# An expert-retrieval stage whose tile and head loops are written out straight on every engine

## The chip, the cores and the metric

The kernel runs on one NeuronCore of a Trainium2 chip. The metric is the device time of one execution in microseconds. The kernel before was timed in 3 runs.

## The reference

Two layers work on 256 context tokens and 512 latent tokens of width 1024. Layer 0 mixes the tokens with a gated recurrent block, layer 1 with grouped-query attention. Behind each mixer stands a product-key expert stage (PEER); layer 1 runs it on the latent tokens alone. Per token and head (8 heads) it scores 2 x 128 half keys, takes the best 16 of each half, the best 16 of their 256 sums, and fetches those experts' rows:

```python
q = (hc @ w_q).reshape(hc.shape[0], PEER_HEADS, 2, D_KEY_HALF)
s = jnp.einsum('chpd,pnd->chpn', q.astype(F32), sub_keys.astype(F32))
s1, i1 = lax.top_k(s[:, :, 0], PEER_TOPK)
s2, i2 = lax.top_k(s[:, :, 1], PEER_TOPK)
...
top_s, pos = lax.top_k(cand_s, PEER_TOPK)
idx = jnp.take_along_axis(cand_i, pos, axis=-1)
g = jax.nn.softmax(top_s, axis=-1)
u = jnp.take(u_tab, idx, axis=0)
act = jax.nn.gelu(jnp.einsum('chkd,cd->chk', u, hc).astype(F32), approximate=False)
w = (g * act).astype(hc.dtype)
return jnp.einsum('chk,chkd->cd', w, jnp.take(v_tab, idx, axis=0))
```

A row of u and v together is 2 x 1024 values in 32-bit floats, 8 KB. Everything is in 32-bit floats.

## The kernel before, in words

The program is a list of stages, with a barrier of all engines between them: `modulation`, `lru_mixer`, `post_mixer`, `peer` for layer 0, then `attn_mixer`, `post_mixer`, `peer` for layer 1. Tokens are held in tiles of 128. In `peer` there are T = 6 tiles in layer 0 (two context tiles, four latent ones) and T = 4 in layer 1. The work of one head of one tile is called a group here; a tile has 8 groups, a group has 16 expert rows per token, and a batch is two of these 16.

The engines share a group as follows. POOL (`block.gpsimd`, L1265 to L1279) issues 16 indirect DMAs per group; each gathers 128 rows of 8 KB, one per partition, into one of the 8 slots of `ring`. Ahead of each batch it waits until the matmuls have released the slots (`row_used`). DVE (`block.vector`) forms the dot product of each row with the tile's tokens (L1331), weighs a batch (L1337), and between the batches does the top-16 searches of group g + 2 (`route_half`, `route_pairs`, `route_experts`, `route_share`), which give POOL its indices. ACT (`block.scalar`) applies the gelu per batch (L1393), builds the diagonal weight matrices (L1400) and copies queries and scores of later groups. PE (`block.tensor`) multiplies a diagonal matrix by the v half of each slot into `acc` (L1526) and releases the slot; between the batches it makes the queries (L1481), their transpose (L1490) and the scores (L1500) of group g + 8, one tile ahead. At a tile's end DVE runs `post_norm` on `acc` (L1010 to L1023), with a square root on ACT (L1465). SP loads the tokens of a tile in two forms, `h2b` (L1259) and the transposed `h2Tb` (L1262), the latter for two tiles ahead.

The order on each engine is written by hand in nested hardware loops. The generator `tiles` opens one loop per stream (context or latent) whose body holds two tiles, tu = 0 and tu = 1, written out after each other. Within a tile, PE and DVE run `Fori(0, PH // 2)` (L1352 on DVE), 4 passes with two groups each; ACT runs 3 passes (L1459) and has the last pair written out behind them; POOL has one loop of N / 2 passes over all groups (N = 8 T, L1268). So DVE's program has six bodies of the loop over heads: two for the context tiles, two for the latent tiles of layer 0 (each runs for two tiles), two for layer 1 (each for two tiles). Numbers that a wait compares with are computed in registers in each pass.

```python
with eng.Fori(0, pairs) as i:
    for tu in range(2):
        yield cond, tu, i * 2 + (2 * first + tu), i + first
```

Since the bodies are the same in every pass, the last tile also does what the others do for the next: queries, scores and searches of groups that do not exist. For it `post_mixer` appends two tiles to `h2T`, copies of the first two (L1083, 1 MB, HBM to HBM), and SP loads them.

## Time and profile before

| what | value |
| --- | --- |
| median of 3 runs | 4725.01 us (4724.07 to 4738.03) |
| profiled execution, span from first to last instruction | 4724.7 us |
| PE busy | 3723.7 us (79%) |
| DVE busy | 3170.9 us (67%) |
| ACT busy | 1401.8 us (30%) |
| POOL busy | 1466.6 us (31%) |
| gathers (queue of POOL) | 1370.58 MB, 72.4% of 16 DMA engines' span |
| instruction fetch (its queue) | 1.18 MB, 0.1% |
| granted TensorE clock, mean | 0.917 |

The span is that of the profiled execution and is 0.3 us under the median of the timed runs. Times in the timeline count from the first instruction. PE is shown busy from a matmul's start to a modelled end, so its share is an upper figure. "Idle" in a row is the time in which the engine had nothing under way ahead of that instruction, and the name behind the arrow is what ended it; "issue" means that no semaphore event in the profile explains it. Layer 0's expert stage gathers from 665 to about 2845 us, layer 1's from 3253 to about 4705 us.

### The profile page before, as it was taken

What the parts mean: (1) busy time and instruction counts of PE and PEld (TensorE: products, weight loads), DVE (VectorE), ACT (ScalarE), POOL (GpSimd) and SP (SyncE); (2) the same over time, 40 slices, a digit from 0 to 9 for tenths busy, and PEclk for the clock granted to TensorE, in tenths of its full rate; (3) what the DMA queues carried; (4) which work ended last, traced back from release to release, by engine and by line L of the source; (5) the groups of instructions that cost most, each with busy time, mean ns of one, the idle gap of its engine ahead of it and who ended that gap; (6) DMA issues with size and microseconds to landing.
All of it is one profiled execution on the core that took longest, in us unless ns stands there. A gap on an engine that the chain in (4) does not pass through costs nothing. (4 is left out here: it accounts for less than half of the span.)

```text
span 4724.7 us, 44712 instructions
## 1 busy us (share of the span) xinstructions
PE 3723.7 (79%) x9752; PEld 1791.9 (38%) x9752; DVE 3170.9 (67%) x7285; ACT 1401.8 (30%) x3166; POOL 1466.6 (31%) x1382
## 2 busy tenths in 40 slices
PE   8899768877777877777887778886777886877787
PEld 1454343433333333333333334444333333333333
DVE  6588547776667777767777675634666776666777
ACT  0298212222222222222222222322222232222222
POOL 0011014433333434443433340001443443443343
PEclk9999889989888999988998999998998998999999
DMA  9433359999999998998998992116998998999998
GB/s 410 141 102 131 111 213 394 398 366 367 361 373 365 400 402 349 386 371 341 407 395 337 372 377 97 56 65 247 379 382 354 388 405 357 373 372 379 357 399 336
DMA packets 227827, 1513.52 MB, mean 320 GB/s; under 512 B 25076, under 2 KB 37700, under 8 KB 57028
## 3 DMA queue, kind: packets, MB, share of 16 engines
q0 software_dynamic: 191680, 1370.58, 72.4%
q1 hardware_dynamic: 33864, 135.29, 7.5%
q10 hardware_dynamic: 2112, 6.03, 0.4%
q14 instruction: 144, 1.18, 0.1%
q8 instruction: 27, 0.44, 0.0%
HBM read 1485.23 MB, written 28.67 MB: 320 GB/s over the span
## 5 line engine op out<-in xcount | busy, mean ns | idle before, releaser
L1526 PE MATMUL peer_acc<-peer_ring,peer_diag 128*128 128x512 f32 x5120 | 2493.0, 635 | 782.3 <-ACT peer_diag L1400 781.9
L1277 POOL DMA_INDIRECT peer_ring<-in_uv,peer_idx x1280 | 1413.1, 1104 | 2265.8 <-PE peer_acc L1526 1976.8
L1331 DVE SCALAR_TENSOR_TENSOR peer_product<-peer_ring,peer_h2b 128x1024 f32<-128x1024 f32 x1280 | 1562.0, 1241 | 616.4 <-DMA peer_ring<-in_uv,peer_idx 451.5
L1526 PEld LDWEIGHTS peer_acc<-peer_ring,peer_diag 128*128 128x128 f32 x5120 | 1005.0, 203 | 2060.5 <-issue 1060.7
L1393 ACT ACTIVATE peer_gelu<-peer_dots 128x2 f32<-128x2 f32 x640 | 130.5, 204 | 1854.4 <-DVE peer_product L1331 1854.2
L1400 ACT ACTIVATE peer_diag<-eye_sb,peer_weight 128x128 f32<-128x128 f32 x1280 | 443.8, 394 | 152.3 <-DVE peer_weight L1337 151.4
L1481 PE MATMUL peer_scorer<-peer_wq,peer_h2Tb 128*128 (+1 forms) x1536 | 368.4, 385 | 28.1 <-DMA peer_keys<-in_sub_keys 28.1
L1481 PEld LDWEIGHTS peer_scorer<-peer_wq,peer_h2Tb 128*128 128x128 f32 x1536 | 296.4, 194 | 141.1 <-issue 108.2
L1337 DVE TENSOR_TENSOR peer_weight<-peer_gelu,peer_share 128x2 f32<-128x2 f32 x640 | 103.2, 161 | 294.6 <-ACT peer_gelu L1393 294.6
L435 PE MATMUL lru_ps<-lru_hT,lru_wx 128*128 128x512 f32 (+1 forms) x640 | 212.7, 488 | 1.2 <-ACT lru_hT L325 1.2
L1100 PE MATMUL post_ps<-out_w,post_mt 128*128 128x512 f32 x368 | 164.1, 606 | 31.9 <-DMA post_mt<-mixed_scratch 31.9
L1331 DVE DVE_READ_ACCUMULATOR peer_product<-peer_ring,peer_h2b 128x1 f32 x1280 | 179.5, 140 | 10.8 <-issue 10.8
L1409 ACT COPY peer_q<-peer_scorer 128x256 f32<-128x256 f32 x96 | 35.7, 372 | 436.9 <-PE peer_scorer L1481 436.9
L435 PEld LDWEIGHTS lru_ps<-lru_hT,lru_wx 128*128 128x128 f32 x640 | 122.1, 191 | 80.7 <-issue 68.9
L1393 ACT ACT_TABLE_LOAD x110 | 141.1, 1283 | 2.0
L232 PE MATMUL mod_ps<-mod_w,mod_act 128*2 128x512 f32 x256 | 113.1, 600 | 14.8 <-DMA mod_w<-in_mod_w 14.8
L408 POOL DMA_DIRECT2D projected_scratch<-lru_h x20 | 11.6, 582 | 340.1 <-ACT lru_h L481 340.0
L1100 PEld LDWEIGHTS post_ps<-out_w,post_mt 128*128 128x128 f32 x368 | 71.1, 195 | 120.5 <-issue 120.5
L1170 DVE MAX8 peer_top<-peer_cand_rest 128x8 f32<-128x128 f32 (+1 forms) x252 | 85.6, 340 | 36.7
L448 PE MATMUL lru_ps<-lru_xc,lru_mods 96*80 96x512 f32 (+1 forms) x256 | 97.1, 526 | 13.2 <-DVE lru_xc L597 9.2
L1387 ACT ACT_TABLE_LOAD x82 | 105.2, 1283 | 1.4
L1010 DVE TENSOR_TENSOR post_r<-post_ps,post_rows 128x1024 f32<-128x1024 f32 x10 | 12.2, 1224 | 112.5 <-PE post_ps L1100 112.5
(175 smaller groups left out, 2763.2 us busy)
## 6 DMA issues: line engine op xcount, KB each, us to landing
mod_w<-in_mod_w SPq DMA_DIRECT2D x24, 2048.0 KB, 15.9
peer_ring<-in_uv,peer_idx POOLq DMA_INDIRECT x1280, 10.3
peer_wq<-in_peer_wq SPq DMA_DIRECT2D x16, 1024.0 KB, 13.4
lru_wx<-in_w_in SPq DMA_DIRECT2D x10, 1024.0 KB, 4.8
projected_scratch<-lru_h POOLq DMA_DIRECT2D x20, 384.0 KB, 2.6
peer_h2Tb<-h2T_scratch SPq DMA_DIRECT2D x14, 512.0 KB, 8.2
out_w<-in_lru_w_out SPq DMA_DIRECT2D x1, 5120.0 KB, 21.9
h_scratch<-post_h2b POOLq DMA_DIRECT2D x10, 512.0 KB, 2.9
```

The lines of the kernel that those rows point to most:

```text
L232: last = nc.tensor.matmul(psum[0:2, u, :], act[:, k, :], wbuf[u][:, k, :], start=k == 0, stop=k == KC - 1)
L435: last = nc.tensor.matmul(dst[:, at:at + n], wx[c % 2][:, k, part * P:(part + 1) * P], hT[:, k, at:at + n], start=k == 0, stop=k == KC - 1)
L448: last = nc.tensor.matmul(dst[0:LB, at:at + n], wg[:, b, d, part * LB:(part + 1) * LB], xc[b % 2][:, at:at + n], start=True, stop=True)
L1100: last = nc.tensor.matmul(ps[:, 2 * u + h, :], mt[u][:, k, :], wo[:, k, h * HALF:(h + 1) * HALF], start=k == 0, stop=k == CH - 1)
L1277: pool.indirect_dma_start(out=ring[:, k % RING, :], out_offset=None, in_=a["uv"], in_offset=bass.IndirectOffsetOnAxis(ap=idx[u][:, k:k + 1 ...
L1331: nc.vector.scalar_tensor_tensor(product[k % 2], ring[:, k % RING, 0:D], 1.0, h2b[tu][:], ALU.mult, ALU.mult, accum_out=dots[u][:, k:k + 1 ...
L1337: nc.vector.tensor_tensor(weight[u][:, part], gelu[u][:, part], share[u][:, part], ALU.mult).then_inc(weight_done, 1)
L1387: nc.scalar.activation(expo[u][:], top[2][:], ACT.Exp, bias=neg_max[:, u:u + 1], accum_out=total[:, u:u + 1]).then_inc(exp_done, 1)
L1393: nc.scalar.activation(gelu[u][:, part], dots[u][:, part], ACT.Gelu).then_inc(gelu_done, 1)
L1400: last = nc.scalar.mul(diag[:, k % RING, :], ident, weight[u][:, k:k + 1])
L1481: last = nc.tensor.matmul(q_bank[u], h2Tb[tu][:, k, :], head(k), start=k == 0, stop=k == KC - 1)
L1526: last = nc.tensor.matmul(acc[:, h, :], diag[:, k % RING, :], ring[:, k % RING, D + h * HALF:D + (h + 1) * HALF], start=False, stop=False)
```

## The change

All loops of `peer` become Python loops: each tile and each group is written out on PE, DVE, ACT, POOL and SP, wait values are constants, and there is no branch inside the stage. Work for groups beyond the last is left out: the loads of tiles T and T + 1, the queries, transposes and scores in the last tile, the searches and exponentials for the two groups past the end. With them the copy of 1 MB in `post_mixer` and its wait go. The gathers, the dot products, the matmuls, the ring of 8 slots and every data dependence stay as they are. Of the diff the following is left out: the `n >= 1` forms of three guards, the semaphore's name, and the size of `h2T`.

```diff
-                store_pair(0)
-
-                pool.dma_start(h2T[T:T + 2], h2T[0:2]).then_inc(wrap_out, 16)
-                with pool.Fori(0, T // 2 - 1) as i:
-                    store_pair(i + 1)
-                pool.wait_ge(wrap_out, 16)
+                with pool.Fori(0, T // 2) as i:
+                    store_pair(i)
...
-        def tiles(eng):
+        def tiles():
 
             for first, pairs, cond in streams:
-                with eng.Fori(0, pairs) as i:
-                    for tu in range(2):
-                        yield cond, tu, i * 2 + (2 * first + tu), i + first
+                for t in range(2 * first, 2 * (first + pairs)):
+                    yield cond, t % 2, t, t // 2
...
-                for cond, tu, t, _ in tiles(sp):
+                for cond, tu, t, _ in tiles():
 
                     sp.wait_ge(x_done, t + 1)
-                    sp.dma_start(h2b[tu][:], h2[ds(t, 1)].rearrange("t p d -> (t p) d")).then_inc(h2_in[tu], 16)
-
-                    sp.wait_ge(q_ps, t * PH + PH)
-                    sp.dma_start(h2Tb[tu][:], h2T[ds(t + 2, 1)].rearrange("t p k n -> (t p) k n")).then_inc(h2T_in[tu], 16)
-                for u in range(2):
-                    sp.wait_ge(h2T_in[u], (T // 2 + 1) * 16)
+                    sp.dma_start(h2b[tu][:], h2[t]).then_inc(h2_in[tu], 16)
+
+                    if t + 2 < T:
+                        sp.wait_ge(q_ps, t * PH + PH)
+                        sp.dma_start(h2Tb[tu][:], h2T[t + 2]).then_inc(h2T_in[tu], 16)
 
...
-                with pool.Fori(0, N // 2) as i:
-                    for u in range(2):
-                        pool.wait_ge(idx_done, i * 2 + (u + 1))
-                        for k in range(TOPK):
-                            if k % BATCH == 0:
-
-                                pool.wait_ge(row_used, i * (2 * TOPK) + (u * TOPK + k + BATCH))
-
-                                pool.sem_inc(slots_granted, 1)
-                            pool.indirect_dma_start(
-                                out=ring[:, k % RING, :], out_offset=None, in_=a["uv"],
-                                in_offset=bass.IndirectOffsetOnAxis(ap=idx[u][:, k:k + 1], axis=0)).then_inc(row_in[k % RING], 16)
+                for g in range(N):
+                    u = g % 2
+                    pool.wait_ge(idx_done, g + 1)
+                    for k in range(TOPK):
+                        if k % BATCH == 0:
+
+                            pool.wait_ge(row_used, g * TOPK + k + BATCH)
+
+                            pool.sem_inc(slots_granted, 1)
+                        pool.indirect_dma_start(
+                            out=ring[:, k % RING, :], out_offset=None, in_=a["uv"],
+                            in_offset=bass.IndirectOffsetOnAxis(ap=idx[u][:, k:k + 1], axis=0)).then_inc(row_in[k % RING], 16)
...
-                for cond, tu, t, pair in tiles(dve):
+                for cond, tu, t, pair in tiles():
                     dve.wait_ge(h2_in[tu], pair * 16 + 16)
                     hold()
-                    with dve.Fori(0, PH // 2) as i:
-                        for u in range(2):
-                            g = t * PH + i * 2 + u
-
-                            steps.base, steps.n = g * ROUTE_STEPS + 2 * ROUTE_STEPS + t * NORM_STEPS, 0
-                            for j in range(NJ):
-                                dot_batch(u, tu, g, j)
-                                weigh_batch(u, g, j)
-
-                                if j == 0:
-                                    dve.wait_ge(sc_ready, g + 3)
-                                    route_half(u, 0)
-                                elif j == NJ // 4:
-                                    route_half(u, 1)
-                                elif j == NJ // 2:
-                                    route_pairs(u, g + 2)
-                                elif j == NJ - 1:
-
-                                    route_experts(u)
+                    for g in range(t * PH, (t + 1) * PH):
+                        u, more = g % 2, g + 2 < N
+                        for j in range(NJ):
+                            dot_batch(u, tu, g, j)
+                            weigh_batch(u, g, j)
+
+                            if j == 0 and more:
+                                dve.wait_ge(sc_ready, g + 3)
+                                route_half(u, 0)
+                            elif j == NJ // 4 and more:
+                                route_half(u, 1)
+                            elif j == NJ // 2 and more:
+                                route_pairs(u, g + 2)
+                            elif j == NJ - 1 and more:
+
+                                route_experts(u)
+                        if more:
                             route_share(u, g + 2)
-                            assert steps.n == ROUTE_STEPS
-                        hold()
-                    steps.base, steps.n = (t + 1) * (PH * ROUTE_STEPS) + 2 * ROUTE_STEPS + t * NORM_STEPS, 0
                     dve.wait_ge(tile_ps, t + 1)
-                    xt = x[:, ds(t + x_first, 1), :].rearrange("p a d -> p (a d)")
+                    xt = x[:, t + x_first, :]
                     post_norm(nc, dve, steps, xt, acc[:].rearrange("p b n -> p (b n)"), g2[:, cond, :], product[0], stats,
                               mv, ln, (acc_read, t + 2), var_done, (root_done, t + 1)).then_inc(x_done, 1)
...
+                        if j == NJ // 4 and g + PH < N:
                             copy_q(u, g + PH)
-                        elif j == NJ // 2:
+                        elif j == NJ // 2 and g + PH < N:
                             copy_qT(g + PH)
-                        elif j == NJ // 2 + 1:
+                        elif j == NJ // 2 + 1 and g + 2 < N:
                             exponentials(u, g + 2)
-                        elif j == NJ * 3 // 4:
+                        elif j == NJ * 3 // 4 and g + PH < N:
 
                             act.wait_ge(sc_ready, g + 1)
-                            slot = sc[:, 2 * i + u, :] if last else sc[:, ds(i * 2 + u, 1), :].rearrange("p a n -> p (a n)")
-                            copy_scores(slot, g + PH)
...
-                for cond, tu, t, _ in tiles(act):
-                    with act.Fori(0, PH // 2 - 1) as i:
-                        for u in range(2):
-                            group(i, tu, t, u, False)
-                    for u in range(2):
-                        group(PH // 2 - 1, tu, t, u, True)
+                            copy_scores(sc[:, head, :], g + PH)
+
+                for cond, tu, t, _ in tiles():
+                    for g in range(t * PH, (t + 1) * PH):
+                        group(g)
...
+                for cond, tu, t, pair in tiles():
+                    if t + 1 < T:
+                        pe.wait_ge(h2T_in[1 - tu], pair * 16 + (16 + 16 * tu))
 
                     pe.wait_ge(acc_read, t + 1)
                     for h in range(2):
                         nc.tensor.matmul(acc[:, h, :], zero[:, 0:P], zero[:], start=True, stop=False)
-                    with pe.Fori(0, PH // 2) as i:
-                        for u in range(2):
-                            for j in range(NJ):
-                                pe.wait_ge(diag_done, t * (PH * NJ) + i * (2 * NJ) + (u * NJ + j + 1))
-                                for k in range(j * BATCH, (j + 1) * BATCH):
-                                    for h in range(2):
-                                        last = nc.tensor.matmul(acc[:, h, :], diag[:, k % RING, :],
-                                                                ring[:, k % RING, D + h * HALF:D + (h + 1) * HALF],
-                                                                start=False, stop=False)
-                                    last.then_inc(row_used, 1)
-
-                                n = t * PH + i * 2 + (u + PH)
-                                head = lambda k: wq[:, ds(i * 2 + u, 1), k, :].rearrange("p a n -> p (a n)")
-                                if j in (0, 1):
-                                    queries(1 - tu, u, head, n, range(j * KC // 2, (j + 1) * KC // 2))
-                                elif j == 3:
-                                    turn_queries(u, n)
-                                elif j == 5:
-                                    score(n)
+                    for g in range(t * PH, (t + 1) * PH):
+                        u, n = g % 2, g + PH
+                        for j in range(NJ):
+                            pe.wait_ge(diag_done, g * NJ + j + 1)
+                            for k in range(j * BATCH, (j + 1) * BATCH):
+                                for h in range(2):
+                                    last = nc.tensor.matmul(acc[:, h, :], diag[:, k % RING, :],
+                                                            ring[:, k % RING, D + h * HALF:D + (h + 1) * HALF],
+                                                            start=False, stop=False)
+                                last.then_inc(row_used, 1)
+                            if n >= N:
+                                continue
+                            if j in (0, 1):
+                                queries(1 - tu, u, lambda k: wq[:, g % PH, k, :], n, range(j * KC // 2, (j + 1) * KC // 2))
+                            elif j == 3:
+                                turn_queries(u, n)
+                            elif j == 5:
+                                score(n)
```

On DVE, in layer 0's first tile, the end of a pass over two groups, the kernel before (L1324 gives the shares of a group, L102 and L1352 are the counter and the loop, L1010 begins the tile's end):

```order
L1323 RECIPROCAL peer_inv<-peer_total 128x1
L102 REGISTER_ALU
L1324 TENSOR_SCALAR peer_share<-peer_expo,peer_inv 128x16
L102 REGISTER_ALU
L1352 REGISTER_ALU
L1352 COMPARE_AND_BRANCH
L1010 TENSOR_TENSOR peer_product<-peer_acc,peer_g 128x1024
```

The same place in the changed kernel (L1316 is the old L1324, L1323 the old L1331):

```order
L1315 RECIPROCAL peer_inv<-peer_total 128x1
L1316 TENSOR_SCALAR peer_share<-peer_expo,peer_inv 128x16
L1323 SCALAR_TENSOR_TENSOR peer_product,peer_dots<-peer_ring,peer_h2b 128x1024 x2
L1329 TENSOR_TENSOR peer_weight<-peer_gelu,peer_share 128x2
L1161 MAX peer_top<-peer_scb 128x8
L1163 MAX_INDEX peer_at<-peer_top,peer_scb 128x8
L1164 MATCH_REPLACE peer_cand_rest<-peer_top,peer_scb 128x128
L1166 MAX peer_top<-peer_cand_rest 128x8
```

The register operations and the branch between the last share and the next dot products are gone; what follows is the next instruction in memory. A pass over two groups had 208 such rows in the loop body; written out, two groups have 90 rows, or 106 where a doubled row counts as two.

On SP, layer 1's loads in the expert stage before (L1259 `h2b`, L1262 `h2Tb`; this body runs for each of two pairs of tiles):

```order
L1259 ISA
L1259 DMA peer_h2b<-h_scratch 128x1024
L1261 ISA
L1262 ISA
L1262 DMA peer_h2Tb<-h2T_scratch 128x1024
L1236 REGISTER_ALU
L1236 COMPARE_AND_BRANCH
```

And all of them in the changed kernel, written out (L1252 and L1256):

```order
L1252 DMA peer_h2b<-h_scratch 128x1024
L1256 DMA peer_h2Tb<-h2T_scratch 128x1024
L1252 DMA peer_h2b<-h_scratch 128x1024
L1256 DMA peer_h2Tb<-h2T_scratch 128x1024
L1252 DMA peer_h2b<-h_scratch 128x1024 x2
L1233 UNCONDITIONAL_BRANCH
```

Four tiles now have four loads of `h2b` and two of `h2Tb`, where the loops issued four of each.

## Rows read from the trace of the kernel before

**Rows 1.** Page, part 2: busy share of the DMA engines in 40 slices, in tenths.

```profile
DMA  9433359999999998998998992116998998999998
```

**Rows 2.** Page, part 5: issue of the gathers, and the dot product.

```profile
L1277 POOL DMA_INDIRECT peer_ring<-in_uv,peer_idx x1280 | 1413.1, 1104 | 2265.8 <-PE peer_acc L1526 1976.8
L1331 DVE SCALAR_TENSOR_TENSOR peer_product<-peer_ring,peer_h2b 128x1024 f32<-128x1024 f32 x1280 | 1562.0, 1241 | 616.4 <-DMA peer_ring<-in_uv,peer_idx 451.5
```

**Rows 3.** Windows, one for each tile of both expert stages.

```profile
core 0: us, PE busy (x) PEld busy (x) DVE busy (x) ACT busy (x) POOL busy (x), PEclk, DMA share, GB/s
665.35:1036.21 370.86, 302.06 (x793) 148.96 (x791) 255.37 (x665) 106.06 (x281) 146.24 (x134) 0.94 0.95 382
1036.21:1413.85 377.64, 282.25 (x692) 132.85 (x692) 254.09 (x636) 100.33 (x264) 133.75 (x128) 0.89 0.90 358
1413.85:1762.67 348.82, 279.58 (x692) 131.99 (x692) 253.62 (x635) 100.47 (x264) 139.92 (x128) 0.93 0.96 388
1762.67:2128.45 365.78, 277.12 (x692) 131.01 (x692) 253.79 (x635) 100.76 (x264) 150.30 (x128) 0.91 0.92 370
2128.45:2484.50 356.05, 280.19 (x692) 131.98 (x692) 253.43 (x635) 100.51 (x264) 137.08 (x128) 0.92 0.94 381
2484.50:2852.04 367.54, 279.41 (x692) 132.03 (x692) 253.37 (x636) 100.22 (x264) 135.71 (x122) 0.91 0.89 355
3252.59:3640.70 388.11, 303.22 (x794) 149.84 (x792) 255.03 (x664) 106.74 (x282) 148.88 (x134) 0.91 0.91 364
3640.70:3989.09 348.39, 276.59 (x692) 130.54 (x692) 253.03 (x635) 100.58 (x264) 143.26 (x128) 0.94 0.97 390
3989.09:4363.70 374.61, 282.18 (x692) 132.95 (x692) 252.95 (x635) 100.41 (x264) 143.36 (x128) 0.90 0.90 362
4363.70:4711.50 347.80, 277.25 (x692) 130.86 (x692) 253.36 (x635) 100.48 (x264) 134.64 (x122) 0.94 0.94 377
```

**Rows 4.** Timeline, DVE: one back edge of the loop over heads.

```profile
1129.36 0.23 DVE L1324 TENSOR_SCALAR peer_share<-peer_expo,peer_inv 128x16 f32<-128x16 f32 x1
1135.69 1.23 DVE L1331 SCALAR_TENSOR_TENSOR peer_product<-peer_ring,peer_h2b 128x1024 f32<-128x1024 f32 x1 [6.09 <-issue]
1140.71 0.08 DVE L1331 DVE_READ_ACCUMULATOR peer_product<-peer_ring,peer_h2b 128x1 f32 x1 [3.79 <-issue]
```

**Rows 5.** Timeline, POOL: the next gather after the same back edge.

```profile
1149.79 1.00 POOL L1277 DMA_INDIRECT peer_ring<-in_uv,peer_idx  x1 [16.52 <-PE peer_acc L1526]
```

**Rows 6.** Windows: saturated, behind a back edge, behind two tile ends (columns as Rows 3).

```profile
1120.00:1130.00 10.00, 7.38 (x19) 2.94 (x17) 6.76 (x20) 5.02 (x10) 4.68 (x4) 1.00 1.01 424
1142.00:1151.50 9.50, 8.09 (x19) 4.37 (x20) 7.93 (x26) 2.69 (x9) 1.41 (x2) 0.73 0.06 22
1427.00:1435.30 8.30, 8.01 (x19) 4.37 (x20) 7.19 (x22) 2.03 (x7) 1.61 (x2) 0.79 0.01 5
2141.50:2155.50 14.00, 7.98 (x19) 4.36 (x20) 10.18 (x28) 3.25 (x10) 1.59 (x2) 0.67 0.02 6
```

**Rows 7.** Waits of DVE, whole run: us in total, times, longest us.

```profile
DVE peer_product L1331 <- issue: 124.5, 21, 7.2
```

**Rows 8.** Waits of DVE, longest row of the stretch 1050 to 1130.

```profile
DVE peer_product L1331 <- DMA peer_ring<-in_uv,peer_idx: 10.9, 10, 1.8
```

**Rows 9.** Timeline, ACT and DVE, first instructions after two tile ends.

```profile
1772.06 1.23 DVE L1331 SCALAR_TENSOR_TENSOR peer_product<-peer_ring,peer_h2b 128x1024 f32<-128x1024 f32 x1 [0.65 <-DVE x_all L1023]
...
2139.06 1.28 ACT L1428 ACT_TABLE_LOAD   x1 [5.99 <-issue]
2143.76 1.23 DVE L1331 SCALAR_TENSOR_TENSOR peer_product<-peer_ring,peer_h2b 128x1024 f32<-128x1024 f32 x1 [6.58 <-issue]
```

**Rows 10.** Timeline, SP: the last transposed load of layer 0.

```profile
2456.16 0.33 SPq L1262 DMA_DIRECT2D peer_h2Tb<-h2T_scratch  x1
```

**Rows 11.** Timeline, DVE: first instruction of the end of layer 1's last tile.

```profile
4711.50 1.23 DVE L1010 TENSOR_TENSOR peer_product<-peer_acc,peer_g 128x1024 f32<-128x1024 f32 x1 [1.25 <-PE peer_acc L1540]
```

**Rows 12.** Timeline, POOL: the 1 MB copy in layer 1's post stage.

```profile
3196.25 0.52 POOL L1083 DMA_DIRECT2D h2T_scratch<-h2T_scratch  x1 [2.96 <-issue]
```

30 lines of the change are left out of this document (13 added, 17 removed).

## Prediction

> **What bounds the kernel now.** I read the views in this order: the 40 slices, the costliest groups, windows of one tile each, the timeline at one place, the waits.
>
> The slices show that the DMA engines are busy for nine tenths or more in most slices of the two expert stages [rows 1]. POOL issues 1280 gathers, 1104 ns each, and idles 1976.8 us for the matmuls to release slots; DVE's dot product idles 451.5 us for rows to land [rows 2]. So the stage is a circle, 8 slots going through transfer, dot product, weight and matmul. While it turns undisturbed, the transfer is the slow part: 424 GB/s at full busy share in the stretch 1120 to 1130 [rows 6]. A gather of 128 rows of 8 KB (1.05 MB) takes 2.47 us at that rate, a tile's 128 gathers 317 us.
>
> The tiles take longer, and unequally [rows 3]. The windows run from one tile's end to the next, so each holds one tile end. Three tiles take 348.82, 348.39 and 347.80 us; I call these clean, mean 348.3. Four others of the kind take 377.64, 365.78, 367.54 and 374.61, one takes 356.05, and the DMA share falls with the excess, from 0.96 or 0.97 to 0.89. PE and DVE are busy for the same time in both kinds, so the long tiles have idle time and no added work. The two first tiles begin with the first gather and compare only with each other: 370.86 and 388.11.
>
> Where it goes, the timeline shows. DVE ends a pass over two groups with the share at 1129.36; its next dot product starts at 1135.69 after 6.09 us for which no semaphore accounts, and one instruction later it stands still another 3.79 us [rows 4]. The next gather comes out only at 1149.79, after 16.52 us of waiting for the matmuls [rows 5], and from 1142.00 to 1151.50 the DMA share is 0.06 [rows 6]. **The ring hides next to none of it**: 9.9 us of standing on DVE are 9 us of idle DMA engines. Of such waits DVE's dot product has 21, 124.5 us in total [rows 7]. Taken tile by tile, 15 stand at the loop's back edges, three are second parts as above, three stand at tile ends. Five of the ten tiles have the 15, three each, one for each backward branch of 4 passes; the other five have none. In layer 0 it is always the second body of the pair, in layer 1 the first, so it hangs on where a body lies in memory and not on the work.
>
> **The change, part by part.**
>
> *Back edges on DVE.* They go. Price by difference against a clean tile [rows 3]: 377.64, 365.78, 367.54 and 374.61 less 348.3 give 29.3, 17.4, 19.2 and 26.3, sum 92.2. The first tile of layer 1 has three such waits, that of layer 0 none: 388.11 - 370.86 = 17.3. One wait costs 5.8 us (17.4 / 3) to 6.4 (19.2 / 3) where nothing else adds; I use 6.1.
>
> *Tile ends.* The outer loops jump too. Behind the end of 2128 ACT stands 5.99 us and DVE 6.58 us ahead of the new tile's first work, where at the clean end of 1772 DVE stands 0.65 [rows 9]; the idle DMA stretch is 14.0 us long and not 8.3 [rows 6]. The tile behind it has no other wait and takes 356.05, so 7.7 more than clean [rows 3]. This goes. Similar excess at the heads of the tiles of 377.64 and 374.61 is already in their terms. The 8.3 us of a clean end stay: post_norm on DVE is unchanged.
>
> *Loads past the end.* Four loads of 512 KB of `h2Tb` go, two per layer. The last one of layer 0 is issued at 2456.16, 28 us ahead of the tile's end [rows 10], so amid saturated gathers. At 424 GB/s each is 1.24 us of all DMA engines, 4.9 in total. Bounds: nothing, if it filled an idle moment; 4.9. I take the upper one, since the stretch is the one without idle.
>
> *Work past the end.* Queries, scores, copies and searches of groups that don't exist lie in the last tile, beside saturated gathers; that tile is already as short as a clean one (347.80) and ends on PE: DVE waits 1.25 us there for the last matmul although it still did the searches [rows 11]. Zero. The cover is that last batch of matmuls, and it is needed no longer once the searches are gone.
>
> *The 1 MB copy.* POOL issues it at 3196.25 [rows 12] and then waits for DVE's next tile anyway. Zero; if it held up a load of that stage, 2 x 2.5 us at the rate above, as a gain.
>
> *Register operations.* A pair of groups shrinks from 208 rows to 106 on DVE. In clean tiles they stand beside waits for rows. The bound on the gain is all idle DMA time of a clean tile besides its end: 4% of 348 is 14 us, less 8.3 is some 6, times 10 tiles 60. The bound below is zero, which I take: the dot product waits for DMA, not for its own sequencer. Half, 28, goes into the range.
>
> *New code on the other engines.* PE and POOL ran bodies without visible fetch waits and now meet each instruction once. Nearest rows: none in the first pass of a tile on DVE, whose longest wait over a whole pass, 1050 to 1130, is for rows [rows 8]; 5.99 us on ACT after a jump [rows 9]. I take zero.
>
> **Sum:** 92.2 + 17.3 + 7.7 + 4.9 = 122.1; 4724.7 - 122.1 = 4602.6. The span stands 0.3 us under the median of the runs, so I say 4603. A measurement of this kernel can tell about 0.3%, 14 us, from no change.
>
> **The rivals.**
>
> *A. Straight code starves DVE.* The second wait of 3.79 us came on straight code, one instruction behind the first [rows 4]: at this load a fetch takes some 4 to 6 us, and a program that is never run twice needs one for every stretch of it. If each of the 40 pairs of groups paid 6.1 us, it would be 244 us more: 4847, slower. From 20 paying pairs up (122 / 6.1) the change loses. Against it: the first pass in every tile is just such code, 208 rows long, and shows no wait of this kind [rows 8]; two groups now need half the rows for the same quarter of a tile's 348 us. Chance 0.05. The Trainium skill says in "Runtime: NRT & Kernel Launch", Instruction fetch mechanics, that instructions come in blocks fetched ahead in sequence, that the crossing is mostly hidden, and that a taken branch out of the two blocks held forces a fetch before work goes on; by that rule this rival comes to nothing, and the trace agrees on both counts (3.79 us right behind a branch, none over a straight pass).
>
> *B. Another engine pays instead.* PE, ACT or POOL stands once per tile for ACT's 6 us [rows 9], 10 x 6 = 60: 4663. For it: PE's body had no such wait at all and its code grows most. Against it: DVE went through its first passes unhindered with 635 busy instructions a tile, and ACT has 264 and POOL 128; PE alone has more, 692 [rows 3]. Chance 0.10.
>
> *C. The waits are not the branch's.* If what the profile calls "issue" at those places belongs to the two groups' hand-over and stays, only the loads go: 4720, the same. Against it: five tiles do the same hand-overs without it [rows 3]. Chance 0.04. The Trainium skill gives about 108 ns for a compare-and-branch in "Advanced Engine Details and Errata", Control Flow Timing; at that price alone DVE's 40 back edges would be 4.3 us, and the total 4715. The trace disagrees at these places: 6.09 us stand there, not 0.1.
>
> **How the numbers follow.** The forecast has 0.81. Its own range: down by the 28 us of register operations to 4575; up to 4629 if back edges count only 6.1 us each and the rest of the long tiles' excess stays (29.3 - 18.3 = 11, 26.3 - 18.3 = 8, and 7.7, 27 in all). To take in the nearer part of B I go to 4645. Faster by more than 0.3% are the forecast and B, 0.91; the same C, 0.04; slower A, 0.05.
>
> **What would show it.** Right: every tile but the first of a layer between 343 and 350 us, DMA share 0.96; no wait "issue" over 2 us ahead of DVE's dot product or ACT's first work of a tile; POOL's waits over 12 us only at tile ends, 9 or 10 of them; PE, DVE and ACT busy slightly less by the work left out; two loads of `h2Tb` fewer in each layer. Wrong: DVE or PE rows with "issue" waits of 4 us or more inside tiles, at places that move on by the same number of instructions each time (A or B); waits as before at every second group (C); or clean tiles and yet a time above 4645, with the gathers' rate under 424 GB/s.

## The result and the profile after

| | before | after |
|---|---|---|
| median, us | 4726.45 (4 runs) | 4541.77 (4 runs, 4532.24 to 4546.40) |
| profiled execution, us | 4725.01 | 4540.16, span 4538.5 |
| ratio to before | | 0.9600, 95% interval 0.9583 to 0.9618 |

The change saves 185 us where 122 were forecast; the time lies below the range, which began at 4575. The page of the changed kernel, parts 1, 2, 3 and 5:

```profile
PE 3655.6 (81%) x9400; PEld 1721.9 (38%) x9400; DVE 3139.6 (69%) x7133; ACT 1307.0 (29%) x3048; POOL 1525.1 (34%) x1380
...
DMA  9433248999999999999999992115999999999998
...
q0 software_dynamic: 191616, 1368.48, 74.4%
...
q8 instruction: 70, 1.15, 0.1%
q14 instruction: 124, 1.02, 0.1%
...
L1510 PE MATMUL peer_acc<-peer_ring,peer_diag 128*128 128x512 f32 x5120 | 2478.6, 633 | 663.6 <-ACT peer_diag L1387 663.2
L1269 POOL DMA_INDIRECT peer_ring<-in_uv,peer_idx x1280 | 1472.7, 1151 | 2014.7 <-PE peer_acc L1510 1604.1
L1323 DVE SCALAR_TENSOR_TENSOR peer_product<-peer_ring,peer_h2b 128x1024 f32<-128x1024 f32 x1280 | 1567.2, 1240 | 520.9 <-DMA peer_ring<-in_uv,peer_idx 507.0
```

Nearly all the eights that stood among the nines of the expert stages [rows 1] are gone. POOL waits 373 us less for the matmuls to release slots, 1604.1 against 1976.8 [rows 2]. Of the dot product's 520.9 us of idle time 507.0 are now waits for rows in flight. The waits of DVE, whole run (us in total, times, longest):

```profile
DVE peer_product L1323 <- DMA peer_ring<-in_uv,peer_idx: 507.0, 551, 2.2
DVE peer_weight L1329 <- ACT peer_gelu L1380: 257.1, 640, 16.3
```

No "issue" wait of DVE in the expert stages is longer than 0.8 us, where 21 of them held 124.5 us [rows 7]. At a tile's end DVE goes on 0.33 us after `post_norm` (timeline of DVE):

```profile
1033.53 1.22 DVE L1023 TENSOR_TENSOR x_all<-peer_product,peer_ln 128x1024 f32<-128x1024 f32 x1
1035.08 1.23 DVE L1323 SCALAR_TENSOR_TENSOR peer_product<-peer_ring,peer_h2b 128x1024 f32<-128x1024 f32 x1 [0.33 <-DVE x_all L1023]
```

The windows, one per tile, answer to [rows 3]:

```profile
core 0: us, PE busy (x) PEld busy (x) DVE busy (x) ACT busy (x) POOL busy (x), PEclk, DMA share, GB/s
668.51:1026.14 357.63, 296.41 (x794) 147.07 (x792) 255.59 (x665) 99.99 (x277) 156.40 (x134) 0.96 0.97 395
1026.14:1368.42 342.28, 279.44 (x692) 131.78 (x692) 254.20 (x635) 93.76 (x259) 143.12 (x128) 0.93 0.98 398
1368.42:1716.77 348.35, 281.97 (x692) 132.71 (x692) 254.19 (x635) 93.80 (x259) 144.85 (x128) 0.93 0.97 388
1716.77:2061.24 344.47, 282.02 (x692) 132.67 (x692) 253.05 (x635) 93.81 (x259) 146.92 (x128) 0.93 0.97 391
2061.24:2405.55 344.31, 277.87 (x692) 131.15 (x692) 254.00 (x635) 93.80 (x259) 148.77 (x128) 0.94 0.97 393
2405.55:2739.93 334.38, 249.38 (x516) 98.52 (x516) 236.14 (x559) 79.74 (x225) 141.47 (x122) 0.94 0.95 390
3140.26:3501.85 361.59, 297.85 (x794) 147.52 (x792) 255.41 (x664) 99.69 (x277) 154.60 (x134) 0.96 0.96 390
3501.85:3845.85 344.00, 274.97 (x692) 129.90 (x692) 253.27 (x636) 93.64 (x259) 147.17 (x128) 0.95 0.98 395
3845.85:4191.93 346.08, 281.14 (x692) 132.16 (x692) 254.33 (x636) 94.01 (x259) 148.03 (x128) 0.93 0.97 390
4191.93:4525.73 333.80, 247.84 (x516) 98.58 (x516) 236.40 (x559) 79.82 (x225) 141.33 (x122) 0.94 0.95 393
```

The forecast had every tile but the first of a layer at clean length, 348.3, and no further gain. Five of these six stand at 342 to 346, 2 to 6 us under it, and the last tile of each layer, which lost its work past the end, at 334, 14 us under it. The two first tiles are 13.2 and 26.5 us shorter; of these 0 and 17.3 were forecast.

### The profile page after: what moved, and what is told of

Read it like the earlier page. It is cut to its first block and busy times, and to the rows that moved or that the text cites. A ratio compares the mean times of both kernels' runs of the same rounds, so it can differ in the third digit from the quotient of the medians.

```text
span 4538.5 us, 36568 instructions
## 1 busy us (share of the span) xinstructions
PE 3655.6 (81%) x9400; PEld 1721.9 (38%) x9400; DVE 3139.6 (69%) x7133; ACT 1307.0 (29%) x3048; POOL 1525.1 (34%) x1380
## 3 DMA queue, kind: packets, MB, share of 16 engines
q8 instruction: 70, 1.15, 0.1%
## 5 line engine op out<-in xcount | busy, mean ns | idle before, releaser
L1269 POOL DMA_INDIRECT peer_ring<-in_uv,peer_idx x1280 | 1472.7, 1151 | 2014.7 <-PE peer_acc L1510 1604.1
L1323 DVE SCALAR_TENSOR_TENSOR peer_product<-peer_ring,peer_h2b 128x1024 f32<-128x1024 f32 x1280 | 1567.2, 1240 | 520.9 <-DMA peer_ring<-in_uv,peer_idx 507.0
L1464 PE MATMUL peer_scorer<-peer_wq,peer_h2Tb 128*128 128x256 f32 x1280 | 308.0, 387 | 27.8 <-DMA peer_keys<-in_sub_keys 27.8
L1464 PEld LDWEIGHTS peer_scorer<-peer_wq,peer_h2Tb 128*128 128x128 f32 x1280 | 247.8, 195 | 120.3 <-issue 92.4
L1323 DVE DVE_READ_ACCUMULATOR peer_product<-peer_ring,peer_h2b 128x1 f32 x1280 | 180.6, 141 | 0.0
L1010 DVE TENSOR_TENSOR post_r<-post_ps,post_rows 128x1024 f32<-128x1024 f32 x10 | 12.2, 1224 | 113.2 <-PE post_ps L1096 113.2
```

What stands on the lines that cost most here:

```text
L1269: pool.indirect_dma_start(out=ring[:, k % RING, :], out_offset=None, in_=a["uv"], in_offset=bass.IndirectOffsetOnAxis(ap=idx[u][:, k:k + 1 ...
L1323: nc.vector.scalar_tensor_tensor(product[k % 2], ring[:, k % RING, 0:D], 1.0, h2b[tu][:], ALU.mult, ALU.mult, accum_out=dots[u][:, k:k + 1 ...
L1464: last = nc.tensor.matmul(q_bank[u], h2Tb[tu][:, k, :], head(k), start=k == 0, stop=k == KC - 1)
```

## Experiments

Each kernel was timed beside runs of the kernel before on the same chip, whose median lay between 4726 and 4735 in all comparisons. So kernels are set against each other by their ratios to it; 0.001 is 4.7 us.

**1. DVE alone written out.** The kernel before; on DVE the two loops become Python loops.

```diff
-                for cond, tu, t, pair in tiles(dve):
+                for cond, tu, t, pair in straight():
...
-                    with dve.Fori(0, PH // 2) as i:
+                    for i in range(PH // 2):
```

> The kernel before, with DVE's loops in both expert stages written out and every other engine still looping; all work past the last tile is kept. Fetch theory: DVE's waits at back edges and tile ends (117 us by the tile differences) go and nothing else: 4725 - 117 = 4608, no 'issue' wait of DVE over 1 us, tiles at 348. If the 62 us that were gained beyond the forecast come from DVE's register operations as well, 4560 to 4580. If the waits were another engine's, 4715 to 4725.

4588.60 us, ratio 0.9691 (0.9675 to 0.9707), between the two times expected. Of DVE's dot product one "issue" wait is left, of 0.3 us. DVE alone brings 146 of the 189 us that the ratio 0.9600 stands for, 24 more than the whole forecast.

**2. All engines but DVE written out.** The same edit on SP, POOL, ACT and PE, as here on PE; DVE loops.

```diff
-                for cond, tu, t, pair in tiles(pe):
+                for cond, tu, t, pair in straight():
...
-                    with pe.Fori(0, PH // 2) as i:
+                    for i in range(PH // 2):
```

> The reverse: PE, ACT, POOL and SP written out, DVE still looping, work past the end kept. Fetch theory: the waits of DVE stay (15 back edges), only ACT's waits at tile ends go, which stood beside DVE's own: 4715 to 4725. If register operations of the other engines slow the circle of the ring, the clean tiles fall to about 344 as in the changed kernel: 40 us less, 4685.

4731.93 us, ratio 0.9997 (0.9984 to 1.0010). DVE's 21 waits stand as before (124.6 us in all). DVE has no new wait, and the time is the same: while DVE loops, the other engines' loops cost nothing, and neither does their long code.

**3. All engines written out, work past the end kept.** The kernel before with every loop written out. Set against the changed kernel, it still has the queries, scores, searches, four loads and the 1 MB copy, as on SP here.

```diff
-                    if t + 2 < T:
-                        sp.wait_ge(q_ps, t * PH + PH)
-                        sp.dma_start(h2Tb[tu][:], h2T[t + 2]).then_inc(h2T_in[tu], 16)
+                    sp.wait_ge(q_ps, t * PH + PH)
+                    sp.dma_start(h2Tb[tu][:], h2T[ds(t + 2, 1)].rearrange("t p k n -> (t p) k n")).then_inc(h2T_in[tu], 16)
```

> All engines written out, but the work past the last tile (loads of tiles T and T+1, queries, scores, copies, searches, the 1 MB copy) kept. By the prediction's step the work past the end costs only its four loads, 5 us: 4547. By the two last tiles of the changed kernel, 13 us shorter than those of before beyond the waits, it costs 28 us and more: 4570 to 4580.

4575.89 us (4556.14 to 4583.98), ratio 0.9671 (0.9654 to 0.9687). From experiment 1 it differs by 0.0020, which is not more than the intervals; from the changed kernel by 0.0071, so some 34 us belong to what is left out, with some 11 us of uncertainty either way by the two intervals. The time lies where the two last tiles of the changed kernel had put it, 4570 to 4580; the prediction had 4.9 for this work.

**4. Code moved by 128.** The kernel before with 128 more semaphore increments on DVE ahead of each expert stage's loops.

```diff
+                for _ in range(128):
+                    hold()
                 dve.wait_ge(iota_in, 16)
```

> The kernel before with 128 semaphore increments put ahead of DVE's loops, where DVE waits for scores anyway. Nothing else moves. Fetch theory: whether a body waits hangs on where it lies in memory, so other tiles than 1, 3 and 5 of layer 0 and 0 and 2 of layer 1 have the three waits; per tile with waits 17 to 30 us, so between 4620 (none) and 4830 (all ten). If the waits belong to the work, the same tiles have them and the time is 4725 to 4730.

4734.17 us, ratio 1.0004 (0.9994 to 1.0014). Two tiles of the windows, one that waited before and one that did not:

```profile
1034.96:1413.07 378.11, 280.25 (x692) 132.33 (x692) 254.02 (x636) 100.34 (x264) 139.07 (x128) 0.90 0.90 360
1413.07:1763.32 350.25, 279.48 (x692) 131.72 (x692) 253.60 (x636) 100.50 (x264) 139.54 (x128) 0.93 0.96 386
```

The same five tiles wait, which was expected of the rival and not of the fetch theory. Either where code lies does not count, or it counts modulo 128 (or a divisor): a step of 128 instructions changes nothing. A body of the loop over heads is 287 instructions in the trace (one of the six has 288), with waits and register operations. If code comes in pieces of 128, a body lies over three pieces or, from a start in the last 30 or 31 places of one, over four; bodies over four would be the waiting ones. The five waiting tiles fit this if the first stage's first body starts at 70 to 83 and the second's at 97 to 127. The next two kernels test it.

**5. Code moved by 64 in the first stage.**

```diff
+                for _ in range(64 if layer == 0 else 0):
+                    hold()
                 dve.wait_ge(iota_in, 16)
```

> The kernel before with 64 more semaphore increments of VectorE ahead of its first expert stage's loop and none ahead of the second's. By pieces of 128 instructions the first body (tiles 1, 3, 5 of the first layer, which waited) then starts at 6 to 19 of a piece and waits no more, the one of tile 0 at 51 to 64 or so of the next does not either, and the one of the other pair's second tile begins to wait: tiles 2 and 4 of the first layer become 364 to 378 us long and tiles 1, 3 and 5 340 to 352. In the second layer, which the 64 shift too, tile 0 stops to wait. Rival, where code lies does not matter: the pattern of before, tiles 1, 3, 5 and 0, 2 long.

4710.94 us in one run. The windows of the first layer's tiles 1 to 5:

```profile
1037.43:1384.31 346.88, 277.21 (x693) 131.04 (x692) 253.42 (x635) 100.56 (x264) 143.42 (x128) 0.94 0.97 389
1384.31:1753.95 369.64, 282.00 (x693) 132.88 (x692) 254.24 (x635) 100.75 (x264) 136.72 (x128) 0.90 0.92 367
1753.95:2106.04 352.09, 280.63 (x693) 131.99 (x692) 253.99 (x635) 100.31 (x264) 140.02 (x128) 0.93 0.96 385
2106.04:2481.38 375.34, 281.70 (x693) 132.82 (x692) 253.98 (x635) 100.56 (x264) 140.52 (x128) 0.90 0.90 361
2481.38:2828.35 346.97, 275.81 (x693) 130.37 (x692) 252.85 (x635) 100.69 (x264) 134.90 (x122) 0.95 0.94 376
```

Tiles 2 and 4 are long now, and 1, 3 and 5 short, as was said beforehand. Tile 3 is 0.09 us above the length expected. A period that divides 128 but not 64 is 128. In the second layer, whose code the 64 increments move too, the long tiles changed from 0 and 2 to 1 and 3; that tile 0 stops was foreseen, that 1 and 3 begin was not. Four tiles wait now and not five, so three back edges fewer: the run is 19 us shorter than the median of the kernel before, and q14 has 130 packets and not 144. The work is the same in every tile; only its code's place moved.

**6. All loops kept, code put in place.** 92 increments in the first stage, 72 in the second.

```diff
+                for _ in range(92 if layer == 0 else 72):
+                    hold()
                 dve.wait_ge(iota_in, 16)
```

> The kernel before, with 92 more semaphore increments of VectorE ahead of its first expert stage's loop and 72 more ahead of the second's (164 in all; everything loops as before). Theory: VectorE's code is brought in pieces of 128 instructions, and a back edge waits where the body of a tile (287 instructions in the trace) lies over four pieces and not three; which bodies wait before (tiles 1, 3, 5 and tiles 0, 2) then puts the first body's start at 70 to 83 and the second stage's at 97 to 127 of a piece, and these increments bring all six bodies to starts from which they lie over three. Then no tile waits at its back edges: tiles of 340 to 352 us throughout, no issue wait of VectorE over 2 us in the tiles, about -105 to -115 us, 4612 to 4628. The waits and nothing else made the long tiles: written-out code then gains 30 to 40 us over this by having no register and branch instructions (VectorE alone written out stood at 4588.6). Rival 1, the waits are not a matter of where the code lies: the same tiles wait, 4725 to 4735. Rival 2, all of the 145 us are the waits: 4585 to 4595 here.

4633.65 us (4629.14 to 4635.19), ratio 0.9789 (0.9773 to 0.9805). All loops stand, and 100 us are gone; the median is 6 us above the time expected. From the page (part 3) and the waits and the timeline of DVE:

```profile
q14 instruction: 70, 0.57, 0.0%
```

```profile
DVE peer_product L1338 <- issue: 14.8, 5, 6.6
```

```profile
2101.36 1.23 DVE L1338 SCALAR_TENSOR_TENSOR peer_product<-peer_ring,peer_h2b 128x1024 f32<-128x1024 f32 x1 [6.64 <-issue]
...
3927.15 1.23 DVE L1338 SCALAR_TENSOR_TENSOR peer_product<-peer_ring,peer_h2b 128x1024 f32<-128x1024 f32 x1 [6.47 <-issue]
```

The fetch packets of q14 fell from 144 in the kernel before to 70. None of the 15 waits at the back edges of the loop over heads is left. Two of the old size remain, one in each layer, behind the tile ends of 2086 and 3912. They are the two backward branches of the loop over pairs, which jumps back over two bodies, over 600 instructions. By the pieces of 128 no place of the code would spare them; in the four places tried (0, 64, 128 and here) they stood each time, with 5.2 to 6.6 us. From here to experiment 1, whose DVE has no loops, it is another 0.0098 or 46 us. Some 15 of them are the waits that are left (14.8 us). The other 30 or so are left for the register and branch instructions of DVE, by difference and not by a run of their own: the page counts 3231 instructions more here than there (44876 and 41645), 164 of them the increments.

**7. Parts of the work past the end put back.** Three kernels, each the changed kernel with one part. The first has the query matmuls of the last tile alone, read by nobody:

```diff
                             if n >= N:
+                                if j in (0, 1):
+                                    for k in range(j * KC // 2, (j + 1) * KC // 2):
+                                        nc.tensor.matmul(q_bank[u], h2Tb[1 - tu][:, k, :], wq[:, g % PH, k, :], start=k == 0, stop=k == KC - 1)
                                 continue
```

> The changed kernel with one part of the work past the end put back: in the last tile of each layer TensorE does the matmuls of the queries of a tile that isn't there, read by nobody; no turns, no copies of ScalarE, no searches. All the work past the end together cost 33 us (4575.9 against 4541.8). In the last tile a gather packet of 8 KB lasted 317 ns on average against 325 in all the other tiles and in the last tile of the kernel that keeps that work. Theory 1, TensorE's reading of two 4 KB-wide operands takes from the gathers' writes: packets back at 323 to 326 ns, last tiles 340 to 344 us, 4555 to 4575. Theory 2, the copies of ScalarE or the searches of VectorE cost it: packets at 317 to 319 ns, last tiles 333 to 335 us, 4538 to 4548.

The second has the queries whole, with turns, scores and copies (on ACT and PE the bound goes):

```diff
-                        if j == NJ // 4 and g + PH < N:
+                        if j == NJ // 4:
                             copy_q(u, g + PH)
```

> The changed kernel with the queries past the end put back whole: in the last tile of each layer TensorE's query matmuls, turns and scores and ScalarE's copies of them; the searches of VectorE past the end stay left out. The matmuls alone cost 22 us (4563.9 against 4541.8). If they are all that the queries cost, 4560 to 4568 here, and the rest of the 33 us (some 11) is the searches'. If the copies and turns cost as well, 4568 to 4576, and the searches nothing.

The third has the searches:

```diff
-                        u, more = g % 2, g + 2 < N
+                        u, more = g % 2, True
```

> The changed kernel with the searches past the end put back: in the last two groups of each layer VectorE searches the highest 16 for two groups that aren't there (7.8 us of work each, by the tables of the changed kernel), with the hand-over of scores and ScalarE's exponentials; no query matmuls. Theory: they lie in the drain of the ring, where no gather is left to hide them, and cost about 2 x 5 = 10 us, 4548 to 4556. Rival: they cost nothing, since VectorE waits for gathers there anyway, 4538 to 4546.

| | median, us | ratio (95%) |
|---|---|---|
| query matmuls alone | 4563.88 | 0.9642 (0.9629 to 0.9655) |
| queries whole, with ScalarE's copies | 4563.19 | 0.9637 (0.9622 to 0.9653) |
| searches | 4543.85 | 0.9601 (0.9585 to 0.9617) |

The matmuls alone cost 0.0042, 20 us, the queries whole no more; the searches, 16.8 us of DVE work in a last tile (253.20 against 236.40 below and in the changed kernel's last window), cost nothing (the theory of 10 us fell). The windows of the second layer's last tile, with the matmuls alone, with the queries whole and with the searches:

```profile
4201.34:4546.30 344.96, 277.89 (x646) 126.69 (x644) 236.23 (x559) 79.84 (x225) 135.79 (x122) 0.92 0.94 381
```

```profile
4205.82:4550.60 344.78, 278.28 (x693) 130.90 (x692) 235.75 (x559) 87.04 (x249) 141.83 (x122) 0.94 0.95 381
```

```profile
4196.24:4529.93 333.69, 252.62 (x517) 100.49 (x516) 253.20 (x635) 86.37 (x235) 137.73 (x122) 0.92 0.95 391
```

The DMA view of single tiles shows how. Each number is the rate in a fortieth of the tile, some 8.6 us. The changed kernel, next to last tile and last tile of layer 1:

```profile
GB/s 420 192 165 371 390 429 419 387 365 427 419 420 382 372 428 424 414 371 419 423 422 405 362 414 423 422 370 373 383 425 423 380 371 412 424 424 322 373 405 423
```

```profile
GB/s 423 211 162 385 425 423 421 422 421 419 418 424 420 422 424 420 413 387 421 425 422 398 405 424 422 423 391 401 424 422 421 361 417 426 423 421 422 422 390 7
```

The last tile again, with the matmuls alone put back:

```profile
GB/s 419 196 148 342 409 426 421 399 384 427 419 423 383 383 418 424 416 357 385 427 425 386 338 349 422 426 412 389 403 426 423 373 370 405 428 422 420 424 377 5
```

Once per group (five slices) the rate falls to some 320 to 390; without query matmuls it holds near 420 for most of the tile. The dips come with the matmuls. Little of a dip is idle time, since the tile's DMA share is 0.97; most of it is packets that take longer. The timeline of PE in the changed kernel shows what happens there:

```profile
3942.39 5.40 PE L1510 MATMUL peer_acc<-peer_ring,peer_diag 128*128 128x512 f32 x8 [3.04 <-ACT peer_diag L1387]
3947.62 1.89 PE L1464 MATMUL peer_scorer<-peer_wq,peer_h2Tb 128*128 128x256 f32 x8
3949.35 3.60 PE L1510 MATMUL peer_acc<-peer_ring,peer_diag 128*128 128x512 f32 x8
3952.78 1.89 PE L1464 MATMUL peer_scorer<-peer_wq,peer_h2Tb 128*128 128x256 f32 x8
3954.51 7.03 PE L1510 MATMUL peer_acc<-peer_ring,peer_diag 128*128 128x512 f32 x16
```

PE waits for ACT ahead of the first row and for nothing behind it: from the first burst of queries on it is behind. Ends of matmuls are modelled, so starts are the safer measure. The second batch with its burst takes 5.16 us from start to start (3949.35 to 3954.51), and two gathers bring a batch every 4.94 (2 x 2.47). The first one takes 6.96 (3942.39 to 3949.35), because its 8 matmuls last 5.40 us and not 3.60. Windows over a batch ahead, over this one, over the next two bursts and behind them:

```profile
3935.65:3939.35 3.70, 3.70 (x8) 1.43 (x8) 3.39 (x11) 0.24 (x1) 1.51 (x2) 1.00 1.00 418
3942.39:3947.62 5.23, 5.23 (x8) 2.21 (x9) 4.64 (x11) 0.90 (x3) 0.77 (x1) 0.67 1.02 423
3947.62:3954.51 6.89, 6.89 (x26) 4.56 (x25) 5.47 (x17) 0.90 (x3) 3.53 (x3) 1.00 0.98 389
3954.51:3960.00 5.49, 5.49 (x14) 2.47 (x13) 2.94 (x8) 1.37 (x5) 2.89 (x3) 1.00 1.01 364
```

Behind the idle 3.04 us the mean granted clock of the first batch is 0.67, since part of it ran at the lower of the two levels (1.2 GHz, 0.50 of 2.4), and 1.00 before and after. So two batches with bursts take 12.1 us where the gathers bring two in 9.9: of the 2.2 us of delay some 1.8 are the slow first batch and the rest the bursts. The last window has the longer packets: the DMA share is 1.01 as before, the rate 364 and not 418.

The trace tells the two apart, for some groups begin at full clock. Two whole groups with queries, from the first weighted matmul to that of the next group; the first has its first batch at clock 1.00, the second is the one above:

```profile
1123.39:1162.90 39.51, 34.05 (x86) 16.32 (x87) 30.60 (x79) 11.44 (x32) 18.36 (x18) 0.96 1.01 416
3942.39:3984.36 41.97, 34.35 (x86) 16.23 (x86) 30.75 (x79) 11.34 (x32) 19.49 (x17) 0.95 1.00 404
```

Measured so over the second to seventh group of every tile, the 8 groups with queries and a first batch at full clock take 40.15 us on average and the 40 with a slow first batch 41.86. In the two last tiles, without queries, the 3 of the first kind take 40.12 and the 9 of the second 40.23; with the matmuls alone put back, the 11 of the second kind there take 41.54. So neither the bursts alone nor the slow batch alone costs much; both in one group cost 1.3 to 1.7 us.

**8. Queries spread.** If PE's delay is the cause, all tiles but the last pay for it, and it can be mended without leaving anything out. On PE, with the turns, the scores and ACT's copies moved to match:

```diff
-                            if j in (0, 1):
-                                queries(1 - tu, u, lambda k: wq[:, g % PH, k, :], n, range(j * KC // 2, (j + 1) * KC // 2))
-                            elif j == 3:
+                            if j < NJ // 2:
+                                queries(1 - tu, u, lambda k: wq[:, g % PH, k, :], n, range(j * KC // 4, (j + 1) * KC // 4))
+                            elif j == 5:
                                 turn_queries(u, n)
-                            elif j == 5:
+                            elif j == 7:
                                 score(n)
```

> The changed kernel with each group's query matmuls spread: two pieces of K in each of the batches 0 to 3 in place of four in each of batches 0 and 1; the copies of q, the turn, its copy, the scores and their copy follow one to three batches later. Nothing is left out or added. In the traces each burst of 1.89 us (8 records) is followed by some 10 us in which the queue moves 340 to 390 GB/s in place of 420; in the last tiles, which have no queries, it moves 420 throughout. Theory 1: in a batch with a burst TensorE needs 3.7 + 1.9 = 5.6 us where a batch of gathers takes 5.2, so slots of the ring come free late; with 3.7 + 0.95 = 4.65 us it keeps up: the tiles with queries go from 344 to 336 to 340 us, 4490 to 4520. Theory 2: the matmuls' share of TensorE's clock or the total matters, not where they stand: 4535 to 4550. Theory 3: the later copies and scores hold up ScalarE and so the weights: 4545 to 4580.

4480.08 us (4477.71 to 4483.11), ratio 0.9462 (0.9448 to 0.9476), 62 us under the changed kernel. The same tile, next to last of layer 1, rate and window, and the last tile:

```profile
GB/s 423 161 148 375 424 423 422 422 422 422 417 422 423 423 422 412 417 346 429 425 410 421 416 424 421 422 368 418 421 427 422 383 426 422 421 423 375 418 425 422
```

```profile
3796.51:4132.24 335.73, 276.75 (x693) 130.77 (x692) 253.12 (x635) 93.43 (x259) 143.26 (x129) 0.94 0.98 401
4132.24:4465.43 333.19, 247.13 (x517) 98.37 (x516) 235.95 (x559) 80.10 (x226) 139.74 (x122) 0.94 0.95 393
```

The tile falls from 346.08 to 335.73 with the same work on PE, and the last one, which has no queries, stays (333.80 and 333.19). By the time reached theories 2 and 3 fall, though the clock has a part in it: the granted clock of the tile is hardly another one (0.93 and 0.94), and slow first batches are still there, but they hardly cost: of the same 48 groups with queries 29 have one and take 40.62 us on average, the other 19 take 40.38. Part of the gain is also that 29 groups have one and not 40. The turns, scores and copies changed place as well; that theirs doesn't matter was not tried alone, but in experiment 7 the matmuls cost as much without them.

**9. Late norm, and both together.** What is left in all rates above is the hole at a tile's head, 161 and 148 in two slices, while DVE normalizes. This kernel leaves two operations of `post_norm` there and does the others in pieces behind batches 1, 3, 5 and 6 of the next group; the square root and the store of a tile on ACT move with them.

```diff
                             dot_batch(u, tu, g, j)
                             weigh_batch(u, g, j)
+                            if g == t * PH and j in pieces:
+                                pieces[j]()
```

> The changed kernel with the end of a tile taken apart: of the layer norm only the first two operations (update times gain, and its sum with the stream, in place) stay between two tiles; the moments, the root, the subtraction and the two affine operations follow behind batches 1, 3, 5 and 6 of the next tile's first group, and the store of the tile behind that group. The gathers of the changed kernel leave the queue idle for 8 to 9 us at each of the 8 inner tile ends while VectorE normalizes. Theory: the queue then is idle for 2 us or less there, and VectorE's 7 to 8 us come out of its waits for gathers: -40 to -60 us from the changed kernel, 4480 to 4505, tiles of 337 to 341 us. Rival 1, the ring was deep enough and the idle time has another cause (the accumulators, the loads of h2): the same as the changed kernel, 4535 to 4550. Rival 2, the first group's longer chain delays its ring as much as the tile's end did: 4525 to 4550, with short idle stretches of DMA in the first group.

> The late norm (4507.5 alone) and the spread queries together, nothing left out. If the first theory of the spread holds the two add up, since they mend different stretches (tile ends, and batches 0 and 1 of each group): 4455 to 4490. If the spread does nothing, 4500 to 4512.

The late norm alone runs in 4507.45 us, ratio 0.9518 (0.9498 to 0.9538), just above the time expected; with the spread queries in 4442.43 us (4439.62 to 4446.29), ratio 0.9382 (0.9368 to 0.9396). That is faster than both kernels of this case, the changed one by 99 us: the two gains, 34 to 39 and 62 to 65, add up. Two tiles of the last kernel:

```profile
1357.21:1689.31 332.10, 276.37 (x692) 129.92 (x692) 253.01 (x636) 93.58 (x259) 147.00 (x128) 0.95 0.99 407
1689.31:2018.64 329.33, 277.88 (x692) 131.27 (x692) 252.54 (x636) 93.25 (x259) 145.95 (x128) 0.95 0.99 410
```

## Why the prediction missed

| Step | forecast, us | found, us |
|---|---|---|
| back edges and tile end | 92.2 + 17.3 + 7.7 = 117.2 | 100 with two long waits left (experiment 6), some 115 with all of them |
| register operations on DVE | 0, at most 60 | some 30, by difference (experiments 6 and 1) |
| other engines written out | 0 | 0 (experiment 2); 9 on top of DVE, within the intervals |
| work past the end, loads and copy | 0 + 4.9 + 0 | 34, of which query matmuls 20 |

Against the forecast that is 2 less, and 30, 9 and 29 more: the 67 us between 122 and the 189 of the ratio.

*Back edges.* Right in mechanism, place and very nearly in size. The 117 took all of a long tile's excess as waits. Rival C, that the waits are not the branch's, is out: they follow the code's place (experiment 5) and go with the loops.

*Tile ends.* As forecast: the uneven end of 2128 is gone with the loop over pairs, whose two branches experiment 6 still shows, and `post_norm` keeps its hole.

*Register operations.* The step took the lower bound because "the dot product waits for DMA, not for its own sequencer". It waits for DMA at some rows only, 450 of 1280 in the kernel before:

```profile
DVE peer_product L1331 <- DMA peer_ring<-in_uv,peer_idx: 451.5, 450, 2.5
```

At the others DVE is the late one, which lets its 30 us come through. Half the bound, 28, was in the range and would have been the better value.

*Work past the end.* **This is the step that failed.** It argued that this work lies "beside saturated gathers" and that the tile is "already as short as a clean one". But the gathers were not saturated in a clean tile: [rows 3] give 388 to 390 GB/s there, [rows 6] 424 when the circle turns freely. The DMA share of 0.96 hid it, since it counts a slow packet as busy. 317 us for the tile's rows and 8.3 for its end are 325, so a clean tile of 348 had 23 us to give; the prediction read only 6 from the share. Some 10 of them are PE's, by bursts of queries behind a slow first batch (344 against 334 in the changed kernel), though PE's busy share of 80% looked like room; some 4 went with DVE's register operations (348 against 344); where the last 9 go, no run shows.

*New code on the other engines, rivals A and B.* DVE, PE and ACT have no long "issue" wait at code that is met once. POOL's short ones grew, from 256.2 us in total to 345.0 (longest 5.4), but with 306.2 of them experiment 2 is no slower than the kernel before. Of the instruction packets q8 has more, 70 in place of 27, and q14 fewer, 124 in place of 144, without any effect of the added ones that shows. The Trainium skill in "Runtime: NRT & Kernel Launch", Instruction fetch mechanics, has fetches ahead in sequence mostly hidden; the trace agrees, with no such wait on DVE's straight code. The same section of the Trainium skill has 16 KiB blocks of 256 instructions, two of them held. By that, code moved by 128 would meet other block edges, and the waits of the first layer would move; experiment 4 shows the same tiles waiting, so for DVE the measurement, a period of 128, decides. The packets of q14 agree: 0.57 MB in 70 of them, 8.1 KB each, and the 256 instructions that experiment 4 adds in all raise them from 144 to 146. The packets of q8, whose number is the same 27 when DVE alone is written out, are 16.4 KB each (1.15 MB in 70).

*What stays open.* The 34 us between experiment 3 and the changed kernel are 20 or 17 by the queries and 0 by the searches; the rest, some 15, is little more than the intervals of the ratios leave room for, and neither the four loads nor the 1 MB copy was tried alone. The profiled execution of experiment 3, at 4556.14 the fastest of four, is only 16 us above that of the changed kernel, and its two last tiles, 340.23 and 346.14 against 334.38 and 333.80, hold 18 of them; so its trace shows the queries' share and no other. That the packets are slowed by late slots, and not by PE's reading beside them, rests on experiment 8, in which the same reads stand spread out and the rate holds, and on the 8 groups of experiment 7 that have the same bursts at full clock and lose nothing; how a late slot lengthens a packet, no run shows. What makes a group's first batch slow or not, with much the same wait ahead of it, was not followed up.

## What to carry to other kernels

In a ring that is bound by transfers, compare the rate in each window with the rate of a free stretch, and not the DMA share: the difference, times the window, is what the other engines still cost. Work that lies in bursts on an engine inside the ring can cost more than its average load says; spread it so that in no batch the engine needs longer than the transfers of the batch, and read the granted clock of the first batch behind each wait, since the delay is the sum of both. A back edge that costs microseconds is seen by which tiles wait; moving the code by some idle instructions tells it from a cause in the work, and here took away most of it while the loops stayed.

## What was unexpected of the hardware

On DVE, waits at back edges depend on where the body lies, with a period of 128 instructions: 64 turned the pattern round, 128 left it as it was, and 92 and 72 took 110 of 124.5 us of waits away. With 15 waiting back edges fewer, experiment 6 fetches 74 packets of 8 KB less, some five for each; with three fewer, experiment 5 fetches 14 less.

While the ring keeps up the queue holds 420 to 425 GB/s. Where PE came some 2 us late, by bursts of matmuls behind a first batch at a granted clock of 0.67, the rate fell to between 320 and 390 in the next one or two slices of 8.6 us, at a DMA share of 0.97 for the tile: the loss shows as longer packets and not as idle time.
